# Two layers on eight cores: sparse attention and the last input tiles inside the levels of a triangular inversion

## What was changed

The tiles with the gates of the delta output (`gz`) go to the end of the input tiles, and the compression goes ahead of them. The scores of the attention (in three rounds), their maxima and exponentials run inside the levels; the first token half's weights and turned tiles run around the last level and between the steps of the delta output. A level now handles all 8 matrices at once, and its two products and updates touch only the columns that the level changes (half of them); the last level updates only the transposed inverse. The delta output is squared, gated, scaled and split by token halves. The output product starts its first two tiles on the delta half of the channels. Of the ada rows, two (16 tiles) are summed beside the output and up tiles instead of in the mixer.

```diff
-STREAM = [("ada1", 16), ("win", 14), ("ada2", 2), ("win", 1), ("ada2", 2), ("win", 2), ("ada2", 2), ("win", 6), ("ada2", 2), ("win", 1),
-          ("ada2", 2), ("tok", 2), ("ada2", 12), ("cmp", 2), ("ada2", 2), ("cmp", 4), ("ada2", 2), ("cmp", 2), ("ada2", 6),
-          ("wout", 8), ("up", 2 * FC), ("down", FC), ("rkmk", 4)]
+STREAM = [("ada1", 16), ("win", 14), ("ada2", 2), ("win", 1), ("ada2", 2), ("win", 2), ("ada2", 2), ("win", 3), ("tok", 2), ("cmp", 8), ("ada2", 2),
+          ("win", 1), ("ada2", 2), ("win", 2), ("ada2", 2), ("win", 1), ("ada2", 4), ("wout", 2)] + [("wout", 1), ("ada2", 1)] * 6
+STREAM += [("ada2", 2), ("up", 5)] + [("ada2", 1), ("up", 3)] * 8 + [("up", 2 * FC - 29), ("down", FC), ("rkmk", 4)]
...
+            behind_x = [[sparse_sums], [lambda: tok(0)], [lambda: win(20)], [lambda: win(22)], [lambda: scores(0)], [lambda: scores(2)]]
+            behind_y = [[lambda: tiles("cmp", cmp)], [hidden_summed, lambda: mod_sum(2), lambda: tok(1)], [compressed, lambda: win(21)],
+                        [compressed_sum, lambda: win(23)], [lambda: scores(1)], [compressed_scores]]
+
+            for l in range(LEVELS - 1):
+                pe.wait_ge(S("lvl_masked"), l + 1)
                 if l:
-                    for b in range(2):
-                        pe.wait_ge(S("inv_xs"), 2 * (l - 1) + b + 1)
-                        for p in range(4 * b, 4 * b + 4):
-                            c = slice((p % 4) * P, (p % 4 + 1) * P)
-                            pe.matmul(ps[:, 2 + b, c], TTm[:, p, :], Xs[:, p, :], start=True, stop=True)
-                            last = pe.matmul(ps[:, 4 + b, c], Xs[:, p, :], TTm[:, p, :], start=True, stop=True)
-                        last.then_inc(S("inv_y"), 1)
-                fill(2 * l + 1)
-
-            pe.wait_ge(S("inv_updated"), 2 * LEVELS)
+                    pe.wait_ge(S("inv_T"), l)
+                for p in range(8):
+                    last = pe.matmul(ps[:, p // 4, (p % 4) * P:(p % 4 + 1) * P], BT[:, p, :], Tm[:, p, :], start=True, stop=True)
+                last.then_inc(S("inv_x"), 1)
+                for piece in behind_x[l]:
+                    piece()
+                if l:
+                    pe.wait_ge(S("inv_xs"), l)
+                    pe.wait_ge(S("inv_TT"), l)
+                    for p in range(8):
+                        last = pe.matmul(changed_of(2, p, l), TTm[:, p, :], parts(Xs[:, p, :], l, 0), start=True, stop=True)
+                    last.then_inc(S("inv_y"), 1)
+                    for p in range(8):
+                        last = pe.matmul(changed_of(3, p, l), Xs[:, p, :], parts(TTm[:, p, :], l, 1), start=True, stop=True)
+                    last.then_inc(S("inv_yt"), 1)
+                for piece in behind_y[l]:
+                    piece()
...
+            pe.wait_ge(S("scores_kept"), 2)
+            mod_sum(3)
+            pe.wait_ge(S("inv_xs"), l)
+            pe.wait_ge(S("inv_TT"), l)
+            for p in range(8):
+                last = pe.matmul(changed_of(3, p, l), Xs[:, p, :], parts(TTm[:, p, :], l, 1), start=True, stop=True)
+            last.then_inc(S("inv_yt"), 1)
+            nsa_turn(0, 0)
+            nsa_turn(0, 1)
+
+            pe.wait_ge(S("inv_TT"), LEVELS)
             for p in range(8):
                 c = slice((p % 4) * P, (p % 4 + 1) * P)
                 pe.matmul(ps[:, p // 4, c], TTm[:, p, :], vb[:, p, :], start=True, stop=True)
             for h in range(GH):
                 last = pe.matmul(ps[:, 2, h * P:(h + 1) * P], kw[:, 4 + h, :], TTm[:, 4 + h, :], start=True, stop=True)
             last.then_inc(step("uw_made"), 1)
...
+            nsa_out(0, 0)
+            nsa_turn(0, 2)
+            nsa_out(0, 1)
+
             pe.wait_ge(*after("uw_kept", 1))
             for h in range(GH):
...
+                last = pe.matmul(ps[:, 2, h * P:(h + 1) * P], kw[:, h, :], U[:, h, :], start=True, stop=True)
             last.then_inc(step("state_made"), 1)
+            for h in range(GH):
+                last = pe.matmul(ps[:, 1, h * P:(h + 1) * P], U[:, h, :], QT[:, h, :], start=True, stop=True)
+            last.then_inc(step("og0_made"), 1)
+            nsa_turn(0, 3)
+            nsa_out(0, 2)
             pe.wait_ge(*after("state_kept", 1))
             for h in range(GH):
...
+                last = pe.matmul(ps[:, 0, h * P:(h + 1) * P], wT[:, h, :], St[:, h, :], start=True, stop=True)
             last.then_inc(step("ws_made"), 1)
...
+            nsa_out(0, 3)
+            og_sum(0)
             pe.wait_ge(S("vnew_made"), 1)
             for h in range(GH):
                 c = slice(h * P, (h + 1) * P)
...
+                pe.matmul(ps[:, 2, c], St[:, h, :], qd[:, h, :], start=True, stop=False)
+                last = pe.matmul(ps[:, 2, c], U[:, 4 + h, :], QT[:, 4 + h, :], start=False, stop=True)
+            last.then_inc(step("og1_made"), 1)
+            nsa_turn(1, 0)
+            nsa_turn(1, 1)
+            nsa_out(1, 0)
+            og_sum(1)
+            for h in range(1, NH):
+                if h + 1 < NH:
+                    nsa_turn(1, h + 1)
+                nsa_out(1, h)
+
+            pe.wait_ge(S("og_lo"), TT)
+            new_x("wout", 1)
...
+            def updated(l):
+
+                dve.wait_ge(S("inv_y"), l)
+                o = every_part(Tm, l, 0)
+                dve.tensor_tensor(o, o, changed(2, l), sub).then_inc(S("inv_T"), 1)
+
+            def updated_T(l):
+
+                dve.wait_ge(S("inv_yt"), l)
+                o = every_part(TTm, l, 1)
+                dve.tensor_tensor(o, o, changed(3, l), sub).then_inc(S("inv_TT"), 1)
...
+            blocks()
+            first_updated()
+            dve.wait_ge(S("inv_TT"), 1)
+            masked(1)
+            ada(RAW1 + 6, 2)
+            sparse_scaled()
+            masked(2)
+            split_lo(dve, ahead(T["tok"][0]))
+            updated(1)
+            updated_T(1)
+            split_lo(dve, ahead(T["tok"][1]))
+            ada(RAW1 + 8, 2)
+            masked(3)
+            row_kept(2)
+            split_lo(dve, ahead(T["win"][20]))
+            updated(2)
+            updated_T(2)
+            split_lo(dve, ahead(T["win"][21]))
+            ada(RAW1 + 10, 2)
+            masked(4)
+            updated(3)
+            updated_T(3)
+            ada(RAW1 + 12, 2)
+            masked(5)
+            dve.wait_ge(*after("cmp_root", 1))
+            dve.scalar_tensor_tensor(kc[:, :], kc[:, :], prm[:, 82:83], rsc[:, :], mul, mul).then_inc(S("kc_made"), 1)
+            scores_kept(0)
+            updated(4)
+            updated_T(4)
+            maxima(0)
+            ada(RAW1 + 14, 2)
+            scores_kept(1)
+            masked(6)
+            maxima(1)
+            scores_kept(2)
+            updated(5)
+            compressed_shifted()
+            updated_T(5)
+            weighed(0)
+            updated_T(6)
+            maxima(2)
+            row_kept(3)
+            dve.tensor_copy(mod[:, 40:48], prm[:, 144:152])
+            dve.wait_ge(S("win_kept"), 24)
+            gz = flat(proj[:, C_GZ:C_GZ + 4, :])
+            dve.tensor_scalar(gz, gz, prm[:, 80:81], None, mul).then_inc(S("gz_made"), 1)
+            weighed(1)
+            dve.wait_ge(S("gz_made"), 1)
+            og_gated(0)
+            dve.wait_ge(*after("uw_kept", 1))
+            dve.wait_ge(*after("ws_made", 1))
+            dve.tensor_tensor(flat(U[:, 4:8, :]), flat(U[:, 4:8, :]), bank(0), sub).then_inc(S("vnew_made"), 1)
             mix_lo(0)
-            nsa_weighed(1)
+            og_scaled(0)
+            og_lo(0)
             for g in range(LEAD):
                 split_lo(dve, T["wout"][g])
+            og_gated(1)
+            og_scaled(1)
+            og_lo(1)
             mix_lo(1)
...
             def wout(j):
 
                 g = T["wout"][j]
                 split_lo(dve, ahead(g))
+                ada(RAW1 + 16 + j, 1)
                 dve.wait_ge(tile_used, nth(g))
-                dve.scalar_tensor_tensor(x[:, j, :], chunk_bank(g), mod[:, 16 + j:17 + j], x[:, j, :], mul, add).then_inc(S("x_new"), 1)
+                dve.scalar_tensor_tensor(x[:, j, :], wout_bank(j), mod[:, 16 + j:17 + j], x[:, j, :], mul, add).then_inc(S("x_new"), 1)
             tiles("wout", wout)
+            link(factors(1, slice(32, 40), mod_row(4), 7))
             dve.memset(zf[:, :], 0.0).then_inc(S("zf_made"), 1)
             norm(1)
 
...
 
                 g, m, o = T["up"][j], j // 2, uc[:, j % 4, :]
                 split_lo(dve, ahead(g))
+                if j in range(3, 25, 3):
+                    ada(RAW1 + 23 + j // 3, 1)
+                if j == 31:
+                    dve.wait_ge(S("mod_summed"), 8)
+                    dve.tensor_tensor(mod[:, 40:48], mod[:, 40:48], mod_row(5), add)
```

More of the change, by code:

```diff
@@ L162, in build_program @@
         sel = at("sel", [P, CORES], f32)
+        csl = at("csl", [P, KC], f32)
         G0 = top[0]
@@ L510, in norm, with new_x, half_sums @@
                     norm_sum(k, c)
[L512 to L520, removed]
```

(197 more changed lines are left out.)

375 lines of the change are left out of this document (138 added, 237 removed).

## The computation

```python
h = rmsnorm(x, norm1_w) * (1 + scale1) + shift1
proj = h @ w_in
...
o_g = gated_delta_chunked(q_g, k_g, v_g, log_decay, beta)
o_g = rmsnorm(o_g, gdn_out_norm_w) * jax.nn.silu(gz.reshape(hd).astype(f32))
...
o_n = nsa_attention(q_n, k_cmp, v_cmp, k_slc, vsl, k_win, vwn, gates)
mixed = jnp.concatenate([o_g.reshape(B, S, GDN_WIDTH), o_n.reshape(B, S, NSA_WIDTH)], axis=-1)
x = x + gate1 * (mixed.astype(x.dtype) @ w_out)

h2 = rmsnorm(x, norm2_w) * (1 + scale2) + shift2
up = causal_dwconv(h2 @ ffn_w_up, ffn_conv_w, ffn_conv_b)
a, b = jnp.split(up, 2, axis=-1)
x = x + gate2 * ((jax.nn.silu(a) * b) @ ffn_w_down)
```

## Where the time went without the edit

| | |
|---|---|
| measured time, median of 3 (range) | 751.82 us (747.0 to 752.22) |
| span of the profiled execution (slowest core, core 5) | 756.3 us (cores 734.0 to 756.3) |
| PE / DVE / ACT / POOL busy | 602.6 / 446.4 / 324.4 / 78.5 us |
| mean granted TensorE clock, core 5 / core 0 | 0.827 / 0.877 |
| DMA | 167.14 MB, mean 221 GB/s |
| ada update on VectorE (L1393, 128x1024) | 34, mean 1282 ns |
| weight split on VectorE (L371) | 112, mean 1222 to 1223 ns |
| TensorE's longest wait in the mixer | 6.2 us, for the softmax weights from VectorE |

### Profiler output for the unedited kernel

One profiled execution on the slowest core, in us unless ns is written; L12 is line 12 of the kernel. 1 busy time (PEld: TensorE's weight loads), 2 busy tenths in 40 slices (PEclk: granted clock), 3 DMA queues, 4 the chain that ended last, 5 costly groups with the idle time before them and its releaser, 6 DMA issues.

```text
span 756.3 us, 11506 instructions; the slowest of 8 cores (734.0 to 756.3 us)
## 1 busy us (share of the span) xinstructions
PE 602.6 (80%) x4709; PEld 515.5 (68%) x4709; DVE 446.4 (59%) x701; ACT 324.4 (43%) x582; POOL 78.5 (10%) x91
## 2 busy tenths in 40 slices
PE   3589988989885898999999999988998977100566
PEld 2589968988774697999999989988765642000111
DVE  3777767878565345777788854457452424797100
ACT  3165576322255334655556643345434210387100
POOL 0100000000000000000000020010000001778710
PEclk9579999999896577788889999999999996555555
DMA  8984436857970089455556655663798999999994
GB/s 266 345 284 140 117 110 208 253 171 200 299 229 3 0 272 345 139 158 165 161 168 191 187 158 175 191 184 125 248 328 297 322 319 309 296 322 328 332 329 166
DMA packets 46293, 167.14 MB, mean 221 GB/s; under 512 B 5432, under 2 KB 5744, under 8 KB 46112
## 3 DMA queue, kind: packets, MB, share of 16 engines
q1 hardware_dynamic: 36000, 130.57, 54.6%
q0 software_dynamic: 10240, 35.83, 14.8%
HBM read 166.24 MB, written 0.14 MB: 220 GB/s over the span
## 4 chain that ended last, share of the span: by engine, by line
PE 64%; POOL 8%; DMA 8%; DVE 7%; ACT 7%; issue 4%; SPq 1%; DVEq 0%; POOLq 0%; ACTq 0%
PE ps L376 13%; PE ps L377 13%; PE ps L378 13%; DMA wrows<-in_v,idx 4%; PE ps L808 4%; DMA raw<-in_w_ada 3%; POOL more L496 3%; POOL raw L496 2%; POOL wrows L496 2%; PE ps L904 2%; PE ps L664 1%; PE ps L905 1%; PE ps L906 1%; PE ps L770 1%; PE ps L676 1%
## 5 line engine op out<-in xcount | busy, mean ns | idle before, releaser
L376 PE MATMUL ps<-hhi,whi 128*128 128x256 f32 x672 | 204.5, 304 | 12.7 <-DVE hlo L1367 8.3
L377 PE MATMUL ps<-hlo,whi 128*128 128x256 f32 x672 | 199.1, 296 | 0.0
L378 PE MATMUL ps<-hhi,wlo 128*128 128x256 f32 x672 | 199.0, 296 | 0.0
L376 PEld LDWEIGHTS ps<-hhi,whi 128*128 128x128 f32 x672 | 139.4, 208 | 17.4 <-issue 10.7
L377 PEld LDWEIGHTS ps<-hlo,whi 128*128 128x128 f32 x672 | 140.2, 209 | 0.4 <-issue 0.2
L378 PEld LDWEIGHTS ps<-hhi,wlo 128*128 128x128 f32 x672 | 139.9, 208 | 0.0
L371 DVE TENSOR_TENSOR wlo<-more,whi 128x1024 fp32r<-128x1024 f32 x55 | 67.1, 1223 | 50.9 <-ACT whi L365 50.9
L371 DVE TENSOR_TENSOR wlo<-raw,whi 128x1024 fp32r<-128x1024 f32 x57 | 69.3, 1222 | 44.9 <-ACT whi L365 44.9
L365 ACT ACTIVATE whi<-raw 128x1024 fp32r<-128x1024 f32 x57 | 60.1, 1056 | 47.6 <-PE ps L378 22.7
L365 ACT ACTIVATE whi<-more 128x1024 fp32r<-128x1024 f32 x55 | 57.9, 1052 | 38.2 <-PE ps L378 28.5
L987 PE MATMUL ps<-wrows,wsel 128*32 128x256 f32 x64 | 7.9, 615 | 58.3 <-DVE wsel L1806 57.6
(11 more groups left out here) (424 smaller groups left out, 1055.5 us busy)
## 6 DMA issues: line engine op xcount, KB each, us to landing
raw<-in_w_ada SPq DMA_DIRECT2D x42, 512.0 KB, 8.2
more<-in_w_up SPq DMA_DIRECT2D x28, 512.0 KB, 4.9
raw<-in_w_win SPq DMA_DIRECT2D x21, 512.0 KB, 6.8
raw<-in_w_up SPq DMA_DIRECT2D x14, 512.0 KB, 8.9
more<-in_w_down SPq DMA_DIRECT2D x14, 512.0 KB, 3.6
more<-in_w_pq SPq DMA_DIRECT2D x11, 512.0 KB, 13.7
more<-in_w_tok SPq DMA_DIRECT2D x8, 512.0 KB, 5.3
raw<-in_w_cmp SPq DMA_DIRECT2D x7, 512.0 KB, 4.5
```

What stands on the lines that cost most here:

```text
L376: pe.matmul(o, wh, bh, start=start, stop=False, skip_group_check=True)
L377: pe.matmul(o, wh, bl, start=False, stop=False, skip_group_check=True)
L378: return pe.matmul(o, wl, bh, start=False, stop=stop, skip_group_check=True)
```

## Expected

Between the inversion's last level and the first output product, a chain of small steps, not an engine, was taken as the bound. Sum: 752 - 22 (tail) + 3 (lower clock) + 4 (given back) - 6 (clock) = 731 us, range 714 to 745.

## Timing with the edit

The kernel now needs 2.8% less time.

The changed kernel takes 728.05 us (median of 4, 726.1 to 730.97) against 750.1 us (median of 4, 747.0 to 752.22) for the kernel before on the same chip: ratio 0.9716, 95% interval 0.9682 to 0.975, faster by 2.8%.

The account below looks back on a forecast made before the run.

Parts of the forecast that it names:

- The tail shrinks from 59 to 37 us, less 3 for the lower clock: Last level to output product: 30 us of TensorE work plus 7 of waits; 22 us saved, 3 taken back for clock.
- The products of a level about halve: In the inversion's levels: an update's products, 3.6 us from first to last, about halve, six times.
- The levels stay at 77 us: Inversion levels: some 10 us of scores come in, products about halve, so the time is left at 77 us.
- 4 us given back in the output and up stages, by VectorE: Output and up stages: sixteen ada tiles move there at 1.28 us of VectorE each; 4 us charged for both stages.
- 6 us back in the output stage through the clock: Slowest core, 266 to 300 us: clock 0.78 after the quiet stretch; at 0.95 this work takes 6 us less.
- The way to the other side: Levels stall 3 us each (21 us), VectorE limits output and up (8 us): about 759 us; slower by over 1%: 0.06.

## Looking back

### Why the prediction was right, and where it was not

The forecast was 731 us from 752, and 728.05 from 750.1 was measured. The main cause is the one that it named: the sparse attention no longer stands as one chain behind the inversion and the delta output. The stretch from the last update of the inversion's levels to the last mixed half, called the tail here, went from 58.4 to 30.1 us (mean of the eight cores), and everything behind the up tiles took as long as before. With the scores, maxima and exponentials put back behind the levels the tail took 47.7 us, and the kernel 733.5 and 743.5 us in its two times; with them in the levels but the turning and weighing of the attention behind the delta output, 45.4 us and 743.5 us in all; with both undone, 56.4 us, and one time of 745.7 us beside 744.9 for the kernel before. Undoing both took back 19.1 of the 25.5 us by which the tail ends earlier. The other 6.4 belong to the rest of the change.

- **"The tail shrinks from 59 to 37 us, less 3 for the lower clock": mechanism right, size too small.** It shrank by 28 us. The forecast put 30 us of TensorE work at full clock, 7 us of waits and 3 us for the lower clock. On the one core that ran its tail at 1.00 (in the kernel with 128 columns put back) TensorE was busy for 23.7 us and idle for 4.0, so the work was over-sized by 6 us and the waits by 3. The lower clock did cost about 2 us: that core's tail took 27.7 us, those at 0.89 took 29.9. What the serial order costs in clock is more: with the scores in the levels and the rest as a serial chain the tail is granted 0.67 on average, interleaved 0.87, and the same products keep TensorE busy for 36.3 and 27.0 us.
- **"The products of a level about halve": wrong.** The two sets of products of a level over 64 columns take 3.67 us from the first start to the last end, against 3.73 before (the prediction had read 3.6 for it). With 128 columns put back, the same products took the same 1.72 us from start to start, and the kernel 723.39 us. Each product loads new weights of 128 columns, and the instructions follow each other 0.108 us apart (1.72 / 16) with 64 and with 128 moving columns; a modulation sum with a single moving column takes 1.84 us for its sixteen, too. The Trainium skill, page "TensorE: Matmul & The Clock Gate", section "LDWEIGHTS (loading the stationary operand)", puts a weight load at about P / 1.2 ns for P weight columns, an estimate of 107 ns for 128. The trace agrees with 108.
- **"The levels stay at 77 us": 2.6 us off, for other reasons than given.** They went from 76.9 to 79.5. About 1.5 of the 2.6 us are two cores with a lower clock (0.87 and 0.89; 85.1 and 83.2 us), the other six take 78.0 on average. Without the scores and one modulation sum the levels take 72.2, so these cost 7.3 us there, where some 10 were forecast. What made the room wasn't the halved products but other parts of the change: with eight of the sixteen deferred ada tiles (weights of the modulation rows, summed on VectorE) back in the levels these took 84.0 us, so those eight are worth 4.5 us. The halved updates on VectorE and the single round of eight matrices are not tested alone.
- **"4 us given back in the output and up stages, by VectorE": size near, cause half wrong.** On cores at full clock the up stage (first to last of 44 up tiles) went from 123.6 to 126.9 us, 3.3 more, and the output stage of the cores that were not slowed by the clock stayed at about 37.4. With fourteen of the sixteen late sums cut to 8 columns, the up stage still took 125.4 us: VectorE's part is 1.5 us. A modulation sum of 1.84 us on TensorE now stands among the up tiles, where none stood before; the forecast forgot it, and its size fits the rest.
- **"6 us back in the output stage through the clock": not a property of the kernel.** Core 5, at 0.78 in that stretch before, went from 41.9 to 37.4 us there and from 131.7 to 127.1 in the up stage. But a clock that low in that stage was seen only on cores 4 and 5 of that one execution (mean clock 0.828 and 0.827 over the span, the other cores 0.861 and more). In twelve other executions of the kernel before, at 747 to 755 us, core 5 had 0.857 to 0.876. Most of the other cores had nothing to win, and the mean of eight moved by 1 us.
- **The way to the other side did not come.** Stalls of 3 us in each level were feared; on core 0 the levels had 5 us of waits in all.

That the sum came within 1 us of the measured 22 us is luck in part: the errors cancelled. The tail brought 9 us more than the net 19 forecast; the clock brought the output stage 1 of the 6 us on the mean core, and the levels cost 2.6 where nothing was charged.

### What to carry to other kernels

A chain of small products that alternates with copies on ScalarE and with VectorE can cost twice, through its waits and through a lower granted clock. Woven into another chain (here the steps of the inversion and of the delta output), TensorE's idle time in the tail fell from 9.1 to 3.1 us and the clock rose from 0.67 to 0.87. Cutting the columns of a product saved TensorE nothing while each product needed fresh weights: here 64 and 128 columns cost 0.108 us an instruction alike. When sums are deferred past a bottleneck, count all of their steps at the new place, the closing product on TensorE among them. A low clock on two cores of one profile is to be compared with other executions before a gain is counted on it.

### What the runs showed of the hardware

- 16 instructions with fresh 128-column float32 weights take 1.72 us from start to start with 64 and with 128 moving columns.
- The granted clock of the tail differed with the order of the work: 0.67 on average where the attention stood alone behind the delta output, 0.76 with the scores behind the levels, with TensorE idle for 9.1 of 45.4 us and 5.8 of 47.7 us, and 0.87 interleaved, idle for 3.1 of 30.1 us. It is no fixed link: with one ada row back, one core had 0.75 in an interleaved tail, the other seven 0.85 to 0.89.
- An idle stretch is followed by the lower level in some places and not in others. Core 0 of the kernel before (the first two lines) had 0.50 for 19.5 us after TensorE did 0.73 us of work in 5.5 us; core 5 of the kernel with 128 columns (the other two) stayed at 1.00 after 1.04 us of work in 4 us:

```profile
230.50:236.00 5.50, 0.73 (x7) 0.64 (x6) 4.69 (x5) 2.08 (x8) 0.00 (x0) 0.97 0.00 0
236.00:255.50 19.50, 12.42 (x47) 9.52 (x47) 8.20 (x35) 10.34 (x37) 0.00 (x0) 0.50 0.01 1
...
223.00:227.00 4.00, 1.04 (x10) 0.82 (x8) 3.59 (x4) 3.76 (x8) 0.00 (x0) 1.00 0.00 0
227.00:236.00 9.00, 8.09 (x54) 6.29 (x53) 1.45 (x3) 3.84 (x9) 0.00 (x0) 1.00 0.01 2
```

- Why the clock also fell within some busy stretches stays open: on core 3 of the changed kernel it was 0.50 in 205 to 215, with TensorE busy all the time, and that core's levels took 85.1 us where core 0's took 78.2:

```profile
205.00:210.00 5.00, 5.00 (x26) 5.00 (x25) 3.95 (x19) 1.34 (x2) 0.00 (x0) 0.50 0.00 0
210.00:215.00 5.00, 5.00 (x25) 4.92 (x26) 0.23 (x1) 0.00 (x0) 0.00 (x0) 0.50 0.02 3
```
